# One decoder layer on one core: a router product in plain fp32, three weight pieces issued at another place, and seats dealt to partitions in another order

## The chip, the cores and the metric

The kernel runs on one core of one Trainium2 chip. The metric is the device time of one execution in microseconds (us), lower is better. TensorE is called PE here, VectorE DVE, ScalarE ACT, GpSimd POOL, and SyncE, whose queue issues nearly all transfers, SP. A transfer of 128 partitions is shared out over the core's 16 DMA engines.

## The reference

One layer over 512 tokens of width 1024, all in fp32. After an attention part and a matrix memory part, the middle and the end of the layer are:

```python
mix = jnp.concatenate([y_a, y_m], axis=-1) @ w_out
x = _layer_norm(DEEPNORM_ALPHA * x + mix, ln1_g, ln1_b)
ffn = _hierarchical_moe(x, rg_w, rg_b, re_w, re_b, e_gate, e_up, e_down)
x = _layer_norm(DEEPNORM_ALPHA * x + ffn, ln2_g, ln2_b)
return x + jax.nn.sigmoid(x @ ple_gate_w) * (p_i @ ple_proj_w)
```

The expert part has 32 experts in 4 groups of 8. A router with 4 + 32 = 36 columns picks for each token one group (the largest of 4 logits) and in it two experts (the two largest of 8), so 1024 pairs of token and expert are worked out. An expert is `silu(x @ gate) * (x @ up) @ down` with a hidden width of 256. Its three matrices are 3 MB together, 96 MB for all. On the inputs given, the reference's router gives the experts between 6 and 103 tokens.

## The kernel before

**Stages.** The first 260 us are projections, attention and the matrix memory. Then comes the product with `w_out` (`token_major(q, t, place)`: quarter q of the weights, tile t of 128 tokens, 12 PE instructions, each operand split into a high and a low half of the fast fp32r format, `three(...)`). `s_wot` counts its finished halves. DVE then makes LayerNorm 1 tile by tile: `mixed(t, half)` (residual and statistics), `norm_centre(t)`, `norm_scale(t)`, with the inverse root from POOL in between (`inverse`). `s_ln` counts the centre and the scale of each tile. The result is called x1 and lies in `mine`, part of the buffer `res`.

**Router.** PE turns x1 tile by tile (`turn_first(t)`, eight transposes into two PSUM banks), ACT copies each bank as the high half into `a_hi`, and DVE makes the low half (`turned_low`, in `low_first(t)`). `route(half)` multiplies with the router's weights as the stationary operand (36 columns) and 256 tokens as the moving one, three PE instructions for each of 8 blocks, so the logits come out with 36 partitions; ACT copies them (`copy_logits`) and PE turns them back (`turn_logits`). From there DVE works out the choice of experts, the place of each token among its expert's tokens, and the tables `row_got` and `row_put` of rows to gather and scatter. PE fills its idle time there with `idle_products`.

**Seats and items.** An expert's tokens sit in seats. A normal work item has 64 seats; seat n takes partition n for the first half of the token's row and partition 64 + n for the second half (2 KB each). A small item has 32 seats and takes quarters of a row. `count_c` holds the numbers 0 to 63 that `seats(number)` compares with a token's place, so column c of the table, and so partition c, gets the token with place `count_c[c]`. POOL gathers an item's rows from `x1_dram` and scatters its results to `pair_dram` with indirect transfers (41 items, 82 transfers); empty seats are left out by an index that is out of bounds.

**Expert phase.** There are 41 items, worked by PE in a fixed order (`PLACES`): `gate_up`, `turn_hidden`, `down`. An expert's weights are three pieces of 1 MB (q = 0, 1 for gate and up, q = 2 for down) in one of six slots; `load(e, s, q)` issues one, on SP's queue, which starts transfers in the order of issue. Slots 0 to 4 are filled before the router is done, from `first_items`, as the buffers that they lie over come free (`slots` lies over `w_hi` and `w_lo`, `rows_x` over `a_hi` and `a_lo`). In between SP stores the x1 tiles (`store(t)`), which the gathers read. When the order of the experts is known (`s_rows` at 3) a loop over `LOADS` issues the rest: for each expert pieces 0 and 1 when the expert that held the slot has been through `gate_up` (`s_gu`), and then piece 2 of the expert before it, after `down` of that slot's holder (`s_dn`). The first of the loop takes a slot in `pa` (slot 5) that needs no such wait.

**End.** After the last loads SP issues `pT`, `ple_proj` and the pieces of `ple_gate` on the same queue (L622 to L626), then the rows of `pair_dram` once all scatters have landed. DVE adds the two expert results to x1, makes LayerNorm 2, PE makes the gate product, and the result is stored.

Of the kernel before, what the change touches and what calls it, by code (L numbers as in the profile page):

```python
# [4 lines left out]
F32 = mybir.dt.float32  # L5
# [3 lines left out]
ALU = mybir.AluOpType  # L9
# [89 lines left out]
def hybrid_layer(nc, d, out, x1_dram, pair_dram, row_dram):  # L99
    ctx = ExitStack()  # L100
    with ctx:
# [154 lines left out]
        logit_rows = take(SEQ)[0:36, :]  # L256
# [52 lines left out]
        wr_raw = y_flat[:, GW + 1024:GW + 1024 + NK * 36].rearrange("p (k c) -> p k c", k=NK)  # L309
# [8 lines left out]
        WR_AT = 3 * GW - NK * 36  # L318
# [39 lines left out]
        s_x1t, s_x1hi, s_x1lo = sem("s_x1t"), sem("s_x1hi"), sem("s_x1lo")  # L358

        s_rc = sem("s_rc")  # L360
        s_wr, s_wrs, s_rp, s_rt, s_ra = sem("s_wr"), sem("s_wrs"), sem("s_rp"), sem("s_rt"), sem("s_ra")
# [157 lines left out]
        def _(sp):  # L519
# [48 lines left out]
            sp.wait_ge(s_yt, HM)  # L568
# [6 lines left out]
            def first_items():  # L575
# [109 lines left out]
        def _(pool):  # L685
# [88 lines left out]
            g.iota(count_c, pattern=[[1, SEATS]], base=0, channel_multiplier=0, **flags).then_inc(s_rc, 1)  # L774
# [16 lines left out]
            pool.wait_ge(s_rc, 15 + FIX)  # L791
            for q in (1, 2, 3):
                g.affine_select(out=quarter_row, in_=quarter_row, compare_op=ALU.is_gt, fill=float(q - 4), base=HALF * q,
                                pattern=[[0, 1]], channel_multiplier=-1).then_inc(s_rc, 1)
                pool.wait_ge(s_rc, 15 + FIX + q)
# [14 lines left out]
            pool.wait_ge(s_rc, 21 + FIX)  # L810
# [76 lines left out]
        def _(act):  # L887
# [186 lines left out]
            def copy_logits(half):  # L1074
                act.wait_ge(s_rp, half + 1)
                c = slice(half * 2 * P, (half + 1) * 2 * P)
                a.activation(logit_rows[:, c], bank[4][0:36, c], ACT.Copy).then_inc(s_ra, 1)

# [4 lines left out]
            for u in range(2 * NT):  # L1083
                t, half = u // 2, u % 2
                act.wait_ge(s_x1t, u + 1)
                a.activation(a_hi[:, 4 * half:4 * half + 4, t * P:(t + 1) * P],
                             turned_1[u][:, :].rearrange("p (k c) -> p k c", k=4), ACT.Copy).then_inc(s_x1hi, 1)
                if u == 1:
                    act.wait_ge(s_wr, 16)
                    act.wait_ge(s_wo, 2)  # L1090
                    a.activation(w_hi[:, WR_AT:3 * GW], wr_raw.rearrange("p k c -> p (k c)"), ACT.Copy)\
                        .then_inc(s_wrs, 1)
                if u == 5:
                    copy_logits(0)
            copy_logits(1)
# [85 lines left out]
        def _(dve):  # L1181
# [373 lines left out]
            def low_first(t):  # L1555
                for u in (2 * t, 2 * t + 1):
                    turned_low(u, turned_1, s_x1hi, s_x1lo)
# [11 lines left out]
            low_first(0)  # L1569
            dve.wait_ge(s_wrs, 1)  # L1570
            v.tensor_tensor(w_lo[:, WR_AT:3 * GW], wr_raw.rearrange("p k c -> p (k c)"),
                            w_hi[:, WR_AT:3 * GW].bitcast(F32), ALU.subtract).then_inc(s_wrs, 1)
# [5 lines left out]
            low_first(1)  # L1578
# [884 lines left out]
```

## Time and profile before

| | us |
|---|---|
| median of 3 runs | 651.04 (649.38 to 651.44) |
| the profiled execution, its own time | 649.64 |
| span of its trace, first to last instruction | 647.9 |
| PE busy | 607.1 (94%) |
| DVE busy | 360.0 (56%) |
| ACT busy | 177.6 (27%) |
| POOL busy | 167.1 (26%) |

The profiled execution takes 1.4 us less than the median and 1.7 us more than its span. Busy shares are averages over stages with different limits; in the expert phase the 16 DMA engines belong beside the five engines. Records of PE end later than the next one starts, since matmuls overlap; the pace of a stream is the distance between starts.

### The profile page before, as it was taken

What the parts mean: (1) busy time and instruction counts of PE and PEld (TensorE: products, weight loads), DVE (VectorE), ACT (ScalarE), POOL (GpSimd) and SP (SyncE); (2) the same over time, 40 slices, a digit from 0 to 9 for tenths busy, and PEclk for the clock granted to TensorE, in tenths of its full rate; (3) what the DMA queues carried; (4) which work ended last, traced back from release to release, by engine and by line L of the source; (5) the groups of instructions that cost most, each with busy time, mean ns of one, the idle gap of its engine ahead of it and who ended that gap; (6) DMA issues with size and microseconds to landing.
All of it is one profiled execution on the core that took longest, in us unless ns stands there. A gap on an engine that the chain in (4) does not pass through costs nothing.

```text
span 647.9 us, 11767 instructions
## 1 busy us (share of the span) xinstructions
PE 607.1 (94%) x4589; PEld 441.4 (68%) x4589; DVE 360.0 (56%) x862; ACT 177.6 (27%) x351; POOL 167.1 (26%) x186
## 2 busy tenths in 40 slices
PE   8999999899999998999799999986699999979996
PEld 6868989687888877887665555554455555435885
DVE  6779999678978685859662112211111121129855
ACT  4673323334244243402101111110011111235221
POOL 2419181001010010521233333332234343110100
PEclk9999999899999998999999999997899999979999
DMA  7512433004003201097998999999999999957003
GB/s 244 213 53 66 178 109 136 1 33 180 1 2 103 110 2 64 30 380 290 402 370 319 416 414 417 418 415 419 415 419 416 417 416 418 403 198 322 1 2 133
DMA packets 30013, 151.33 MB, mean 234 GB/s; under 512 B 6588, under 2 KB 6868, under 8 KB 16000
## 3 DMA queue, kind: packets, MB, share of 16 engines
q1 hardware_dynamic: 24352, 142.10, 54.9%
q0 software_dynamic: 5600, 8.42, 3.5%
q8 instruction: 38, 0.62, 0.4%
q14 instruction: 23, 0.19, 0.1%
HBM read 146.67 MB, written 12.98 MB: 246 GB/s over the span
## 4 chain that ended last, share of the span: by engine, by line
PE 56%; DVE 12%; DMA 9%; issue 4%; ACT 1%; POOL 1%; SPq 1%; DVEq 0%; ACTq 0%
PE bank L2236 13%; PE bank L1885 7%; PE bank L1887 7%; PE bank L1886 7%; PE bank L2292 7%; DMA slots<-in_w_exp_dram 5%; DMA rows_x<-in_ple_gate_dram 4%; PE bank L2252 3%; PE bank L2226 2%; PE bank L2269 1%; PE bank L2008 1%; PE bank L1980 1%; DVE res L1359 1%; PE bank L1995 1%; PE bank L2186 1%
## 5 line engine op out<-in xcount | busy, mean ns | idle before, releaser
L1787 DVE COPY rows_x<-bank 128x128 f32<-128x128 f32 (+1 forms) x41 | 10.9, 267 | 181.0 <-PE bank L2284 103.3
L1885 PE MATMUL bank<-w_hi,a_hi 128*128 128x384 f32 (+1 forms) x240 | 88.8, 370 | 1.6 <-DVE a_lo L1541 1.6
L1887 PE MATMUL bank<-w_hi,a_lo 128*128 128x384 f32 (+1 forms) x240 | 87.1, 363 | 0.0
L1886 PE MATMUL bank<-w_lo,a_hi 128*128 128x384 f32 (+1 forms) x240 | 87.1, 363 | 0.0
L1885 PE MATMUL bank<-a_hi,w_hi 128*128 128x512 f32 (+1 forms) x176 | 68.8, 391 | 2.3 <-DVE a_lo L1541 1.5
L1886 PE MATMUL bank<-a_lo,w_hi 128*128 128x512 f32 (+1 forms) x176 | 66.9, 380 | 0.0
L1887 PE MATMUL bank<-a_hi,w_lo 128*128 128x512 f32 (+1 forms) x176 | 66.9, 380 | 0.0
L837 POOL DMA_INDIRECT pair_dram<-rows_x,row_put x26 | 26.4, 1015 | 103.1 <-ACT rows_x L1110 103.1
L1885 PEld LDWEIGHTS bank<-w_hi,a_hi 128*128 128x128 f32 x240 | 45.8, 191 | 7.1 <-DVE a_lo L1541 2.0
L2236 PE MATMUL bank<-raw,rows_x 128*64 128x256 f32 x416 | 47.7, 381 | 1.9 <-DMA raw<-in_w_exp_dram 1.4
L1887 PEld LDWEIGHTS bank<-w_hi,a_lo 128*128 128x128 f32 x240 | 45.5, 190 | 4.5
L1886 PEld LDWEIGHTS bank<-w_lo,a_hi 128*128 128x128 f32 x240 | 45.6, 190 | 4.3
L1110 ACT ACTIVATE rows_x<-bank 128x512 f32<-128x512 f32 (+1 forms) x41 | 21.3, 519 | 97.0 <-PE bank L2292 72.9
L2236 PEld LDWEIGHTS bank<-raw,rows_x 128*64 128x64 f32 x416 | 29.7, 137 | 21.9 <-issue 6.1
L1105 ACT ACTIVATE pa<-bank 128x128 f32<-128x128 f32 (+1 forms) x41 | 10.6, 259 | 114.9 <-PE bank L2236 92.7
L1885 PEld LDWEIGHTS bank<-a_hi,w_hi 128*128 128x128 f32 (+1 forms) x176 | 31.9, 181 | 12.5 <-issue 2.6
L714 POOL TENSOR_TENSOR w_lo<-raw,w_hi 128x1024 fp32r<-128x1024 f32 x12 | 29.6, 2472 | 27.9 <-ACT w_hi L895 27.9
L1887 PEld LDWEIGHTS bank<-a_hi,w_lo 128*128 128x128 f32 (+1 forms) x176 | 31.8, 181 | 6.6
L1886 PEld LDWEIGHTS bank<-a_lo,w_hi 128*128 128x128 f32 (+1 forms) x176 | 31.9, 181 | 5.7
L741 POOL TENSOR_TENSOR small<-small 128x4 f32<-128x4 f32 x4 | 4.4, 1103 | 112.7 <-DVE small L1402 112.7
L819 POOL DMA_INDIRECT y<-x_dram,row_got x26 | 26.8, 1031 | 25.4 <-DVE row_put L1706 17.8
L2292 PE MATMUL bank<-raw,rows_x 128*64 128x512 f32 x104 | 26.9, 641 | 6.0 <-issue 5.5
(302 smaller groups left out, 1114.0 us busy)
## 6 DMA issues: line engine op xcount, KB each, us to landing
raw<-in_w_exp_dram SPq DMA_DIRECT2D x45, 1024.0 KB, 21.3
slots<-in_w_exp_dram SPq DMA_DIRECT2D x24, 1024.0 KB, 23.5
pa<-in_w_exp_dram SPq DMA_DIRECT2D x21, 1024.0 KB, 19.0
raw<-in_w_in_dram SPq DMA_DIRECT2D x19, 512.0 KB, 3.7
raw<-in_w_wide_dram SPq DMA_DIRECT2D x4, 1536.0 KB, 7.1
raw<-in_w_out_dram SPq DMA_DIRECT2D x4, 1024.0 KB, 7.7
rows_x<-in_w_exp_dram SPq DMA_DIRECT2D x4, 1024.0 KB, 17.7
raw<-pair_dram SPq DMA_DIRECT2D x8, 512.0 KB, 8.7
```

Source lines behind the costliest of these rows:

```text
L714: g.tensor_tensor(ring(w_lo, i), raw[:, r * PW:(r + 1) * PW], ring(w_hi, i).bitcast(F32), ALU.subtract).then_inc(s_wlo, 1)
L819: g.indirect_dma_start(out=x_got[s], out_offset=None, in_=x1_halves, in_offset=bass.IndirectOffsetOnAxis(ap=row_got[:, c:c + 1], axis=0), ...
L837: g.indirect_dma_start(out=pair_halves, out_offset=bass.IndirectOffsetOnAxis(ap=row_put[:, c:c + 1], axis=0), in_=y_out[s], in_offset=None ...
L1110: a.activation(y_out[s][:, 0:width], bank[4 + s % 2][:, 0:width], ACT.Copy).then_inc(s_outa, 1)
L1787: v.tensor_copy(ht[:, 0:width], bank[1][:, 0:width]).then_inc(s_ht, 1)
L1885: t_.matmul(o, lh, rh, start=first, stop=False)
L1886: t_.matmul(o, lh, rl, start=False, stop=False)
L1887: return t_.matmul(o, ll, rh, start=False, stop=last)
L2226: mm = t_.transpose(bank[2 + s % 2][:, c * P:(c + 1) * P], x_got[s][:, c * P:(c + 1) * P], ident[:, :])
L2236: mm = t_.matmul(gu_bank[par][f * SEATS:(f + 1) * SEATS, 0:2 * P], xt[par][:, at_:at_ + SEATS], expert_rows(s, q)[:, c, f * 2 * P:(f + 1) ...
L2252: mm = t_.matmul(o, xt[par][:, at_:at_ + HALF], cols, start=q == 0 and c == 0, stop=q == 1 and c == 3)
L2292: mm = t_.matmul(bank[4 + par][half * SEATS:(half + 1) * SEATS, :], ht[:, f * SEATS:(f + 1) * SEATS], expert_rows(s, 2)[:, 2 * half + f, : ...
```

## The change

1. **Router.** The transposed x1 is copied once by ACT into `x1_t` (in `rows_x`, where `a_hi` lies) without halves; DVE's `low_first` and the split of the router's weights go. `route(t)` works on one tile of 128 tokens in plain fp32, with the tokens as the stationary operand (128 columns) and the 36 router columns as the moving one. The logits come out with tokens on partitions, so `copy_logits` and `turn_logits` go.
2. **Order on PE and DVE.** The four remaining `token_major` products come before all transposes. The scale of the last tile is made in two halves, each with its own count in `s_ln`, and the last tile's two halves are turned separately.
3. **Order on SP.** The down pieces of slots 4, 2 and 3 are issued earlier, among the x1 stores; piece 0 of slot 4 now waits for all four router products, and the first expert of the loop gets piece 2 right behind its pieces 0 and 1. The router's weights go into `pa` and no longer wait for `s_yt`.
4. **Seats.** `count_c` is filled by two iotas through a rearranged view. In each block of 32 partitions, the eight groups of four partitions get the places 0 to 7 in rising order, 8 to 15 in falling order, 16 to 23 in rising, 24 to 31 in falling: place 0 on partition 0, place 1 on partition 4, place 7 on 28, place 8 on 29, place 15 on 1, place 16 on 2.

```diff
-        logit_rows = take(SEQ)[0:36, :]
-        wr_raw = y_flat[:, GW + 1024:GW + 1024 + NK * 36].rearrange("p (k c) -> p k c", k=NK)
+        wr_raw = pa[:, 2048:2048 + NK * 36].rearrange("p (k c) -> p k c", k=NK)
+        x1_t = rows_x[:, 0:NK * SEQ].rearrange("p (k t) -> p k t", k=NK)
...
-            sp.wait_ge(s_yt, HM)
             sp.dma_start(wr_raw, d["w_router"]).then_inc(s_wr, 16)
...
+                sp.wait_ge(s_yt, HM)
+                load(SLOTS, SLOTS, 2)
                 def store(t):
-                    sp.wait_ge(s_ln, 2 * t + 2)
+                    sp.wait_ge(s_ln, 2 * t + (3 if t == NT - 1 else 2))
...
+                sp.wait_ge(s_wo, 2)
+                load(2, 2, 2)
                 store(1)
+                load(3, 3, 2)
                 sp.wait_ge(s_wot, 2 * NT)
                 load(2, 2, 0)
+                store(2)
                 load(2, 2, 1)
-                store(2)
                 load(3, 3, 0)
                 store(3)
                 load(3, 3, 1)
-                sp.wait_ge(s_rp, 2)
-                for s in (2, 3):
-                    load(s, s, 2)
-                for q in range(3):
-                    load(SLOTS, SLOTS, q)
+                load(SLOTS, SLOTS, 1)
+                sp.wait_ge(s_rp, NT)
+                load(SLOTS, SLOTS, 0)
...
-                    if i:
-                        m = LOADS[i - 1]
-                        if BEHIND[m] is not None:
-                            sp.wait_ge(s_dn, LAST[BEHIND[m]] + 1)
-                        load(before, SLOT[m], 2)
+                    if BEHIND[n] is None:
+                        load(e, SLOT[n], 2)
+                    elif BEHIND[LOADS[i - 1]] is not None:
+                        sp.wait_ge(s_dn, LAST[BEHIND[LOADS[i - 1]]] + 1)
+                        load(before, SLOT[LOADS[i - 1]], 2)
...
-            g.iota(count_c, pattern=[[1, SEATS]], base=0, channel_multiplier=0, **flags).then_inc(s_rc, 1)
+            dealt = count_c.rearrange("p (h a b r) -> p r h a b", h=2, a=8, b=2)
+            g.iota(dealt[:, 0], pattern=[[HALF, 2], [1, 8], [16, 2]], base=0, channel_multiplier=0, **flags)\
+                .then_inc(s_rc, 1)
+            g.iota(dealt[:, 1], pattern=[[HALF, 2], [-1, 8], [16, 2]], base=15, channel_multiplier=0, **flags)\
+                .then_inc(s_rc, 1)
...
+            dve.wait_ge(s_ln, 2 * NT - 1)
+            dve.wait_ge(s_rs, NT)
+            scale_half(0)
+            scale_half(1)
...
-            def route(half):
-                pe.wait_ge(s_x1lo, 4 * half + 4)
-                c = slice(half * 2 * P, (half + 1) * 2 * P)
+            def route(t):
+                if t == 0:
+                    pe.wait_ge(s_wr, 16)
+                pe.wait_ge(s_x1v, 2 * t + 2)
                 for k in range(NK):
-                    mm = three(bank[4][0:36, c], wr_hi[:, k, :], wr_lo[:, k, :], a_hi[:, k, c], a_lo[:, k, c],
-                               k == 0, k == NK - 1)
+                    mm = t_.matmul(bank[4][:, t * 36:(t + 1) * 36], x1_t[:, k, t * P:(t + 1) * P], wr_raw[:, k, :],
+                                   start=k == 0, stop=k == NK - 1)
                 mm.then_inc(s_rp, 1)
...
-            token_major(1, 2, 2).then_inc(s_wot, 1)
+            for t in (2, 3):
+                token_major(1, t, 2).then_inc(s_wot, 1)
+                token_major(3, t, 3).then_inc(s_wot, 1)
             turn_first(0)
-            token_major(3, 2, 3).then_inc(s_wot, 1)
-            token_major(1, 3, 2).then_inc(s_wot, 1)
             turn_first(1)
-            token_major(3, 3, 3).then_inc(s_wot, 1)
+            route(0)
             turn_first(2)
-            pe.wait_ge(s_wrs, 2)
-            route(0)
+            route(1)
+            route(2)
             turn_first(3)
-            turn_logits(0)
-            route(1)
-            turn_logits(1)
+            route(3)
```

Two places of the built program show where instructions now stand. First PE at the end of the router, before the change: `res` is x1, `ident` the identity of a transpose, `pa` the logits that ACT copied, and 36x256 a product with 36 router columns and 256 tokens.

```order
L2134 MATMUL bank7<-ident,res 128x128 [waits s_ln]
L2134 MATMUL bank7<-ident,res 128x128 x3
L2134 MATMUL bank3<-ident,res 128x128 x4
L2160 MATMUL bank0<-ident,pa 128x36 [waits s_ra]
L2160 MATMUL bank0<-ident,pa 128x36
L1885 MATMUL bank4<-a_hi,w_hi 36x256 [waits s_x1lo]
L1886 MATMUL bank4<-a_lo,w_hi 36x256
```

The last seven rows of PE's router after the change, up to the idle products; the products read the weights from `pa` and x1 from `rows_x`.

```order
L2148 MATMUL bank7<-ident,res 128x128 [waits s_ln]
L2148 MATMUL bank7<-ident,res 128x128 x3
L2148 MATMUL bank3<-ident,res 128x128 [waits s_ln]
L2148 MATMUL bank3<-ident,res 128x128 x3
L2140 MATMUL bank4<-pa,rows_x 128x36 [waits s_x1v]
L2140 MATMUL bank4<-pa,rows_x 128x36 x7
L2167 MATMUL bank3<-a_lo 128x512 x25
```

The last product now waits for ACT's copy (`s_x1v`), not for DVE's low half (`s_x1lo`); it is eight products of 36 columns, not 24 of 256, and no transposes follow it. The last tile's transposes wait twice.

Next SP's issues between the first store of x1 and the first piece that needs the experts' order, before the change (`raw` holds slots 0 and 1, `slots` 2 and 3, `rows_x` and `y` slot 4).

```order
L586 DMA x1_dram<-res 128x1024 [waits s_ln]
L573 DMA slots<-in_w_exp_dram 128x2048 [waits s_wot]
L573 DMA slots<-in_w_exp_dram 128x2048
L586 DMA x1_dram<-res 128x1024 [waits s_ln]
L573 DMA slots<-in_w_exp_dram 128x2048
L586 DMA x1_dram<-res 128x1024 [waits s_ln]
L573 DMA slots<-in_w_exp_dram 128x2048
L573 DMA slots<-in_w_exp_dram 128x2048 [waits s_rp]
L573 DMA slots<-in_w_exp_dram 128x2048
L573 DMA rows_x<-in_w_exp_dram 128x2048 x2
L573 DMA y<-in_w_exp_dram 128x2048
L607 TENSOR_LOAD order [waits s_rows]
```

The same stretch of SP after the change, from the first weight piece behind the six of slots 0 and 1.

```order
L571 DMA y<-in_w_exp_dram 128x2048 [waits s_yt]
L586 DMA x1_dram<-res 128x1024 [waits s_ln]
L590 DMA gn_half<-in_ln2_gb_dram 4x512
L571 DMA slots<-in_w_exp_dram 128x2048 [waits s_wo]
L586 DMA x1_dram<-res 128x1024 [waits s_ln]
L571 DMA slots<-in_w_exp_dram 128x2048
L571 DMA slots<-in_w_exp_dram 128x2048 [waits s_wot]
L586 DMA x1_dram<-res 128x1024 [waits s_ln]
L571 DMA slots<-in_w_exp_dram 128x2048 x2
L586 DMA x1_dram<-res 128x1024 [waits s_ln]
L571 DMA slots<-in_w_exp_dram 128x2048
L571 DMA rows_x<-in_w_exp_dram 128x2048
```

Three pieces now stand ahead of the wait for `s_wot`, and one piece, not five, stands behind the wait for the router's products.

## Rows read from the trace of the kernel before

**Rows 1.** The page, 40 slices of 16.2 us: granted clock and DMA share, in tenths.

```profile
PEclk9999999899999998999999999997899999979999
DMA  7512433004003201097998999999999999957003
```

**Rows 2.** Chain that ended last, whole span: start, us, what.

```profile
551.59 28.72 DMA rows_x<-in_ple_gate_dram
```

**Rows 3.** Windows: length, busy of PE, PEld, DVE, ACT, POOL; clock, DMA share, GB/s.

```profile
301.00:306.00 5.00, 4.32 (x27) 3.48 (x26) 4.90 (x9) 1.09 (x2) 1.51 (x1) 1.00 0.21 54
...
340.00:344.00 4.00, 4.00 (x39) 2.47 (x34) 0.29 (x2) 0.53 (x2) 1.00 (x1) 1.00 0.43 102
344.00:561.00 217.00, 202.56 (x2238) 117.89 (x2240) 41.05 (x118) 31.25 (x79) 73.92 (x73) 0.97 1.02 415
561.00:580.00 19.00, 14.36 (x175) 7.42 (x164) 1.68 (x7) 4.41 (x8) 3.56 (x4) 0.84 0.57 229
...
595.00:598.00 3.00, 2.02 (x9) 1.65 (x10) 2.96 (x5) 1.24 (x1) 0.00 (x0) 1.00 0.24 101
```

**Rows 4.** DVE in order of time: start, us, line, operation [idle before].

```profile
296.85 1.28 DVE L1541 TENSOR_TENSOR a_lo<-bank,a_hi 128x512 fp32r<-128x512 f32 x2
...
301.48 1.27 DVE L1528 SCALAR_TENSOR_TENSOR res<-res,small,pa 128x1024 f32<-128x1024 f32 x1
302.67 0.68 DVE L1512 SCALAR_TENSOR_TENSOR res<-res,bank 128x512 f32<-128x512 f32 x1
...
304.00 1.27 DVE L1535 SCALAR_TENSOR_TENSOR res<-res,small,pa 128x1024 f32<-128x1024 f32 x1
...
306.39 0.68 DVE L1512 SCALAR_TENSOR_TENSOR res<-res,bank 128x512 f32<-128x512 f32 x1
...
308.14 1.28 DVE L1528 SCALAR_TENSOR_TENSOR res<-res,small,pa 128x1024 f32<-128x1024 f32 x1
309.93 1.28 DVE L1535 SCALAR_TENSOR_TENSOR res<-res,small,pa 128x1024 f32<-128x1024 f32 x1 [0.52 <-POOL small L803]
...
317.74 0.31 DVE L1614 TENSOR_TENSOR pa<-bank,pa 128x144 f32<-128x144 f32 x1 [3.86 <-PE bank L2160]
```

**Rows 5.** PE in order of time, same columns.

```profile
294.53 1.03 PE L2134 MATMUL bank<-ident,res 128*128 128x128 f32 x8
...
311.27 1.09 PE L2134 MATMUL bank<-ident,res 128*128 128x128 f32 x8 [1.72 <-DVE res L1535]
...
317.39 0.31 PE L2160 MATMUL bank<-ident,pa 36*128 36x36 f32 x2 [0.47 <-ACT pa L1077]
```

**Rows 6.** ACT in order of time, same columns.

```profile
311.96 1.09 ACT L1086 ACTIVATE a_hi<-bank 128x512 fp32r<-128x512 f32 x2 [1.99 <-PE bank L2134]
```

**Rows 7.** Two streams of short PE work elsewhere, in order of time.

```profile
19.58 0.44 PE L1932 MATMUL bank<-ident,raw 36*128 36x36 f32 x4
...
255.47 2.40 PE L2028 MATMUL bank<-pa,res 128*128 128x129 f32 x20
```

**Rows 8.** Issues of POOL and SP in order of time, same columns.

```profile
329.38 1.26 POOL L819 DMA_INDIRECT y<-x_dram,row_got  x1 [17.81 <-DVE row_put L1706]
...
332.45 0.91 SPq L573 DMA_DIRECT2D pa<-in_w_exp_dram  x2
342.16 2.05 SPq L573 DMA_DIRECT2D raw<-in_w_exp_dram  x2
344.39 0.33 SPq L573 DMA_DIRECT2D pa<-in_w_exp_dram  x1
...
347.49 1.20 SPq L573 DMA_DIRECT2D pa<-in_w_exp_dram  x2
350.92 0.33 SPq L573 DMA_DIRECT2D raw<-in_w_exp_dram  x1
...
357.96 2.06 SPq L573 DMA_DIRECT2D raw<-in_w_exp_dram  x2
```

**Rows 9.** DMA queues: packets, MB, share of 16 engines.

```profile
q0 software_dynamic: 5600, 8.42, 3.5%
```

More of the change, by code:

```diff
@@ L790, in _ @@
             g.memset(quarter_row, -4.0).then_inc(s_rc, 1)
-            pool.wait_ge(s_rc, 15 + FIX)
+            pool.wait_ge(s_rc, 16 + FIX)
             for q in (1, 2, 3):
@@ L1073, in _ @@
             y_high(7)
-            def copy_logits(half):
-                act.wait_ge(s_rp, half + 1)
-                c = slice(half * 2 * P, (half + 1) * 2 * P)
-                a.activation(logit_rows[:, c], bank[4][0:36, c], ACT.Copy).then_inc(s_ra, 1)
             def ple_out(u):
@@ L1085, in _ @@
                 act.wait_ge(s_x1t, u + 1)
[L1086 to L1095, printed above, removed]
+                a.activation(x1_t[:, 4 * half:4 * half + 4, t * P:(t + 1) * P],
+                             turned_1[u][:, :].rearrange("p (k c) -> p k c", k=4), ACT.Copy).then_inc(s_x1v, 1)
             act.wait_ge(s_rt, RT_GROUP)
@@ L1553, in mixed, with scale_half @@
                     norm_variance(t, s_bn, 3 * t + 2, s_ve)
-            def low_first(t):
-                for u in (2 * t, 2 * t + 1):
-                    turned_low(u, turned_1, s_x1hi, s_x1lo)
+            def scale_half(half):
+                t, c = NT - 1, slice(half * 512, (half + 1) * 512)
+                v.scalar_tensor_tensor(out=mine[:, t, c], in0=mine[:, t, c], scalar=rs8[:, t:t + 1], in1=ln_b[:, c],
+                                       op0=ALU.mult, op1=ALU.add).then_inc(s_ln, 1)
             mixed(0, 0)
@@ L1609, in top @@
                 settle()
-            dve.wait_ge(s_rp, 3)
+            dve.wait_ge(s_rp, NT)
             dve.wait_ge(s_rb, 16)
-            dve.wait_ge(s_rc, 20 + FIX)
-            step(v.tensor_tensor(logit, bank[0][:, 0:NT * 36].rearrange("p (t c) -> p t c", t=NT),
+            dve.wait_ge(s_rc, 21 + FIX)
+            step(v.tensor_tensor(logit, bank[4][:, 0:NT * 36].rearrange("p (t c) -> p t c", t=NT),
                                  r_bias.unsqueeze(1).broadcast_to([P, NT, 36]), ALU.add))
@@ L2155, in route @@
                 mm.then_inc(s_rp, 1)
-            def turn_logits(half):
-                pe.wait_ge(s_ra, half + 1)
-                for t in (2 * half, 2 * half + 1):
-                    mm = t_.transpose(bank[0][:, t * 36:(t + 1) * 36], logit_rows[:, t * P:(t + 1) * P],
-                                      ident[0:36, 0:36])
-                if half:
-                    mm.then_inc(s_rp, 1)
-            def turn_first(t):
-                pe.wait_ge(s_ln, 2 * t + 2)
-                turn_tile(t, turned_1, s_x1t, s_x1lo)
@@ L2170, in _ @@
-            token_major(1, 2, 2).then_inc(s_wot, 1)
+            def turn_first(t):
+                for half in range(2):
+                    pe.wait_ge(s_ln, 2 * t + 2 + (half if t == NT - 1 else 0))
+                    for k in range(4):
+                        mm = t_.transpose(turned_1[2 * t + half][:, k * P:(k + 1) * P],
+                                          mine[:, t, (4 * half + k) * P:(4 * half + k + 1) * P], ident[:, :])
+                    mm.then_inc(s_x1t, 1)
+            for t in (2, 3):
+                token_major(1, t, 2).then_inc(s_wot, 1)
+                token_major(3, t, 3).then_inc(s_wot, 1)
@@ L2203, in _ @@
             places()
-            idle_products(bank[3], a_hi[:, 2, :], 11)
+            idle_products(bank[3], a_lo[:, 7, :], 11)
             def tables(ready, count):
@@ L2298, in run @@
                     tables(4, FIXED)
-                    idle_products(bank[3], a_hi[:, 2, :], 24)
+                    idle_products(bank[3], a_lo[:, 7, :], 24)
                     tables(TB_FIXED + 3, REST)
-                    idle_products(bank[3], a_hi[:, 2, :], 4)
+                    idle_products(bank[3], a_lo[:, 7, :], 4)
                     turn_tokens(0, 0)
```

26 lines of the change are left out of this document (7 added, 19 removed).

## The prediction

> **What bounds the kernel now.** I read the page's slices first. The DMA share is at nine tenths or more from 356 to 567 us, and the clock dips in the slices from 437 to 470 and from 567 to 583 us [rows 1]. So the expert phase has two candidates, PE and the 16 DMA engines, and the chain of waits says which one decides its end: a load of `ple_gate`, issued at 551.59, lands 28.72 us later, at 580.3, and the end of the layer follows from it [rows 2]. The windows say why it took that long. From 344 to 561 us the DMA share is 1.02, so the queue is never empty; PE is busy for 202.6 of these 217 us and so has 14.4 us to spare [rows 3]. The end of the phase is therefore the first late transfer plus all bytes behind it, and moves with whatever moves that queue.
>
> Two things in the windows are not bytes. Between 340 and 344 us the share is 0.43: the queue runs dry once, since SP waits until 342.16 for PE to free a slot [rows 3, 8]. And at the end, from 561 to 580 us, it is 0.57: a queue that had been full drains over 19 us. Elsewhere a queue without gathers in front of it ends sharply: from 595 to 598 us the mean is 0.24, so 0.7 us of work and then nothing [rows 3]. At 561 us some engines are done and others have 19 us left: in the expert phase they got unequal shares, and a load has landed only when the slowest engine's part has.
>
> Ahead of the expert phase the bound is another one, the path from the last projection over LayerNorm 1 and the router to the tables. DVE scales the last tile from 309.93 to 311.21, PE turns it at 311.27, ACT copies until 313.05, then come DVE's low halves, 24 product passes, ACT's copy and two transposes at 317.39, and DVE reads the logits at 317.74 [rows 4 to 6]. What is saved here moves the tables, the order, SP's release at 332.45 and PE's first item by the same amount.
>
> **The router, term 1.** DVE first. At 296.85 it makes low halves of x1 [rows 4]; now tile 2 starts there. The steps, as distances between starts in rows 4: first half of a tile 304.00 - 302.67 = 1.33, second half with its variance 308.14 - 306.39 = 1.75, centre 302.67 - 301.48 = 1.19, a scale 1.2, from the last centre to its scale 309.93 - 308.14 = 1.79. So 296.85 + 1.33 + 1.75 = 299.9 (centre 2), 301.1 (tile 3, first half), 302.5 (scale 2), 303.7 (tile 3, second half), 305.4 (centre 3), 307.2 (scale, now two halves of about 0.65): the halves of x1 are ready at 307.9 and 308.5, where the whole was at 311.21. This needs the last projection by 303.7. PE had three of the four left at 294.53; 36 instructions at 0.23 (128x512 fp32r) end at 302.8 plus 0.3, so the cover is half a microsecond, and each tenth beyond it would be paid in full.
>
> PE from 302.8: a turned tile takes 0.87 (1.03 for eight, less the last one's tail) [rows 5], ACT 1.09 for its two copies [rows 6]. A product of tokens times router has 8 blocks, and a plain fp32 product runs as two passes (the 20 records of L2028 are ten products), so 16 passes a tile, each with 128 stationary columns and 36 moving ones. No row has just that. The nearest is L1932, 128 stationary and 36 moving columns in fp32: four take 0.44 us, and two of the same kind take 0.31 (L2160), so one more costs 0.065 [rows 5, 7]. Bounds: nothing at all below, and above 2.40 / 20 = 0.12, the pass of L2028, which streams 129 columns [rows 7]. I take 0.065, so 1.04 a tile. PE then does turn 0 and 1 until 304.5, route 0 until 305.6, turn 2 until 306.5, route 1 and 2 until 308.6, turn 3 until 309.5; ACT has copied its second half at 310.3; route 3 with its tail ends at 311.6, and DVE reads the logits at 311.7, which is **6.0 us** sooner than 317.74. With 0.12 a pass the same walk gives 2.6, with free passes 7.6.
>
> A rule stands against this. The Trainium skill, "TensorE: Matmul & The Clock Gate", section "LDWEIGHTS (loading the stationary operand)", says that a weight load takes its columns divided by 1.2 GHz whatever its rows; and its section on weight-path modes leaves fp32 out of the fast load. By that, 107 ns a pass for 128 columns, the walk would give 3.4 us, an estimate, and the sum below 636.5. The passes of L1932 have 128 fp32 columns too and follow one another at 65 ns, so I stay with the row.
>
> **The queue, terms 2 and 3.** Term 1 shifts the whole expert phase. The three down pieces issued sooner are not a term: all fifteen pieces of slots 0 to 4 were in before SP's release at 332.45 and are again, and the queue, at a share of 0.21 between 301 and 306 before, now works through [rows 3]. The x1 stores stand behind more pieces of 2.5 us (1.05 MB at 415 GB/s), and the gathers wait for them: busy until about 302 before, plus the three down pieces, plus three more pieces and two stores of half a piece is 302 + 7.5 + 7.5 + 2.5 = 319.5 for the last store. The first gather, 329.38 before, will want it at 323.4 [rows 8]: a cover of 4 us.
>
> What does count is the first loop expert's third piece. Before, SP issued two pieces of `pa` at 332.45, and the third only at 344.39, behind two waits for PE [rows 8]. Now it fills the hole before 342: 4.00 x (1 - 0.43) = 2.3 us [rows 3]. Not all of it is kept. Five pieces issued from 342.16 to 348.4 and one at 350.92 are 6 x 2.5 = 15 us of work, done near 359 with the gathers between them, and the next is issued at 357.96, when PE lets it [rows 8]: the queue had a microsecond or two in hand there, so a piece less leaves it nearly dry. Between 0 and 2.3 I take **1.5 us**.
>
> Term 3 is the uneven end. If all 16 engines finished together, the last byte would land earlier by the idle share of that window, 19 x (1 - 0.57) = **8.2 us** (8.4 measured against the full 1.02) [rows 3]. What is uneven there is not the weights: 128 equal rows each, and loads alone end sharply. It is the gathers and scatters. Their queue moves 8.42 MB [rows 9], just the 1024 pairs with 4 KB in and 4 KB out (8.39 MB), half of what 41 full items would. The seats filled are always the lowest, and the reference's experts have 6 to 103 tokens, so the rows of low partitions are full in nearly every item and the highest of each 32 seldom. The new order spreads any number of tokens over the eight groups of four partitions to within one. The bounds are 0 (an engine's share does not hang on the partition) and 8.4; since nothing else uneven is left, I take 8.2.
>
> The Trainium skill, "DMA: Bandwidth & Descriptors", section "The descriptor swizzle", says that an engine serves groups of four neighbouring partitions, 32 apart. With the reference's token counts this gives, as an estimate, a slowest engine 9.8 us above the mean before and 0.3 after; the sum would be 632.7. No trace here names an engine.
>
> PE has the room for terms 2 and 3: 9.7 of its 14.4 spare us [rows 3]. Behind the phase every step hangs on landings of this queue (the embedding on `ple_proj`, ACT on `ple_gate`, the pair rows on the last scatter, whose weights are in it too) and moves along. DVE's dropped low halves and split of the router's weights cost nothing further; the second iota on POOL stands in a stretch where POOL waits for DVE.
>
> **Sum.** 6.0 + 1.5 + 8.2 = 15.7; 649.64 - 15.7 = 633.9, so **634 us**. It is made against the profiled execution; the median of the runs shown, 651.04, is 0.2% above that.
>
> **The rivals.**
> - *The unevenness is not the seats'.* If an engine's share does not follow the partition, term 3 is gone: 642. For it: no row names an engine. Against: the sharp ends elsewhere. Chance 0.10.
> - *PE becomes the bound.* At a mean clock of 0.97, 217 us hold 13 us at the lower level, 1.2 GHz, which cost 6.5 us of PE work [rows 3]; these dips follow its waits for weights. Doubled, PE needs 202.6 + 6.5 = 209.1 of the 207.3 us left: about 636. For it: PE waits as long as DMA binds. Against: fewer late pieces, fewer waits. Chance 0.08.
> - *The clock falls in the router.* From 302.8 PE has only transposes and short passes. At 1.2 GHz its turns and passes take twice as long, the logits come at 319, term 1 is -1.5: 641. Against: the clock stays full there now, with gaps of 1.7 us [rows 1, 5]. Chance 0.06.
> - *Slower: passes that do not overlap.* If each pass waits for its own weights, 64 passes lie on the path. From 0.34 us a pass, all 15.7 us and 0.3% more are gone (17.7 us over four tiles, 4.4 each on top of 1.04); at 0.4 it is 655. Against: five times the pace of rows 7. Chance 0.03.
>
> **How the numbers follow.** The forecast has 0.70; no change at all I leave 0.03. Its own bounds are 2.6 to 7.6, 0 to 2.3 and most of 8.4, so 631 to 639; rivals 1 and 3 lie at 641 and 642. From 630.5 to 641.5 leaves out the slower case, part of rival 1 and the chance that two terms fail together, some 2 in 10. A measurement of this kernel can tell a change from none at about 0.3%, 2 us: faster 0.93, within it 0.03, slower 0.04.
>
> **What would show it.** DVE's first read of logits near 312; 16 passes a tile at 0.065; SP's release near 326; three `pa` pieces in one row there; a DMA share that falls from 1.0 to 0 within 3 us at its end; the second `ple_gate` piece landing near 565; ACT's rounding right behind it. Wrong it would be if the share again sags over 15 us or more, if PE shows long rows at a low clock while the queue is short of work, or if the gathers wait for the stores.

## The result, and the profile after

The changed kernel takes 644.62 us (median of 7 runs, 640.67 to 646.80), the kernel before 649.76 (median of 7 beside it). The ratio is 0.9907, 95% interval 0.9885 to 0.9930: 5 us faster by the medians and 6 by the ratio, where the prediction said 634 and a range of 630.5 to 641.5. The profiled execution took 646.80, the slowest of the seven; its span is 645.0.

The page, the granted clock and the DMA share in 40 slices, now of 16.1 us:

```profile
PEclk8999999999999998999699999997989999989999
DMA  6621515004001400189959999999999999968003
```

The clock reads 0.6 in the slice from 306 to 322 us, where [rows 1] has 0.9, and the DMA share 0.5 in the one behind it. The windows (columns as in [rows 3]):

```profile
306.00:312.00 6.00, 6.00 (x56) 5.88 (x54) 3.61 (x6) 2.07 (x5) 3.27 (x2) 1.00 1.01 424
312.00:318.00 6.00, 5.31 (x27) 4.91 (x26) 0.00 (x0) 1.19 (x2) 0.00 (x0) 0.51 1.01 421
318.00:324.00 6.00, 6.00 (x20) 4.93 (x20) 4.55 (x26) 0.33 (x2) 0.00 (x0) 0.63 1.02 428
324.00:330.00 6.00, 5.85 (x53) 4.44 (x52) 3.89 (x19) 1.37 (x2) 0.00 (x0) 1.00 0.59 249
330.00:335.00 5.00, 5.00 (x23) 4.13 (x23) 4.48 (x29) 0.00 (x0) 2.59 (x3) 1.00 0.12 31
...
344.00:372.00 28.00, 27.67 (x310) 15.93 (x309) 5.08 (x15) 4.12 (x10) 8.24 (x9) 1.00 0.97 363
...
565.00:569.00 4.00, 3.41 (x88) 2.35 (x82) 0.57 (x3) 1.17 (x3) 0.98 (x1) 1.00 1.01 418
569.00:573.00 4.00, 2.15 (x18) 0.98 (x19) 0.01 (x1) 0.39 (x1) 1.96 (x2) 0.82 0.84 348
573.00:577.00 4.00, 4.00 (x9) 1.75 (x8) 0.73 (x1) 1.91 (x1) 0.00 (x0) 0.75 0.26 104
```

From 312 to 324 us the clock is near half, in the middle of the router path. From 324 to 335 us the DMA share is 0.59 and then 0.12: all early pieces are in, and SP still waits for its release. At the end the share goes from full to a quarter in 8 us, where it sagged over 19 [rows 3].

DVE in order of time: its last residual row of tile 1, the scale halves of the last tile, and the first read of the logits.

```profile
293.68 0.69 DVE L1504 SCALAR_TENSOR_TENSOR res<-res,bank 128x512 f32<-128x512 f32 x1 [1.30 <-PE bank L1876]
...
308.78 1.41 DVE L1549 SCALAR_TENSOR_TENSOR res<-res,small,pa 128x512 f32<-128x512 f32 x2 [0.52 <-POOL small L808]
318.79 0.31 DVE L1603 TENSOR_TENSOR pa<-bank,pa 128x144 f32<-128x144 f32 x1 [8.60 <-PE bank L2140]
```

PE from the first turned tile (L2148 turns, L2140 is the router's product, L2167 the idle products):

```profile
304.29 1.91 PE L2148 MATMUL bank<-ident,res 128*128 128x128 f32 x16
306.15 1.95 PE L2140 MATMUL bank<-pa,rows_x 128*128 128x36 f32 x16
307.93 1.07 PE L2148 MATMUL bank<-ident,res 128*128 128x128 f32 x8
308.84 3.85 PE L2140 MATMUL bank<-pa,rows_x 128*128 128x36 f32 x32
312.50 1.95 PE L2148 MATMUL bank<-ident,res 128*128 128x128 f32 x8
315.13 3.63 PE L2140 MATMUL bank<-pa,rows_x 128*128 128x36 f32 x16 [0.69 <-ACT rows_x L1086]
318.56 7.73 PE L2167 MATMUL bank<-a_lo 128*128 128x512 f32 x25
```

Sixteen passes take 1.78 us between starts (307.93 - 306.15), so 0.11 a pass, and the last tile's sixteen take 3.6: that is the lower clock. SP's release with three `pa` pieces and what it issues behind, and the load of the chain of waits:

```profile
334.87 1.42 SPq L571 DMA_DIRECT2D pa<-in_w_exp_dram  x3
344.56 2.05 SPq L571 DMA_DIRECT2D raw<-in_w_exp_dram  x2
349.89 1.20 SPq L571 DMA_DIRECT2D pa<-in_w_exp_dram  x2
353.32 9.09 SPq L571 DMA_DIRECT2D raw<-in_w_exp_dram  x3
362.59 0.37 SPq L571 DMA_DIRECT2D pa<-in_w_exp_dram  x1
```

```profile
550.03 27.71 DMA rows_x<-in_ple_gate_dram
```

The release is at 334.87, 2.4 us later than before [rows 8], and the load lands at 577.74 instead of 580.31 [rows 2].

For what follows every profiled execution is cut at the same four events. M is the start of DVE's fourth residual row (293.68 above, 292.08 before), up to which all these kernels do the same work. Then come DVE's first read of the logits, SP's release, and the landings of the 16 parts of the last early `ple_gate` load (their mean, and how far the last lies behind it, from the marks in the trace). "Clock" says when the clock records show the lower level, 1.2 GHz, between 300 and 330 us.

```
kernel         M       logits-M  release-logits  mean landing  last part    clock at 1.2 GHz
                                                 -release      -mean
before         292.08  25.66     14.71           239.2         8.7          -
after          293.68  25.11     16.08           239.0         3.9          312.2-322.4
snake_only     290.07  27.23     14.69           239.7         2.6          312.4-315.8
plain_seats    290.69  22.47     15.90           238.5         8.1          313.4-316.8
route_early    291.85  24.52     16.72           238.6         2.5          311.1-321.3
clock_fill     293.46  23.92     14.71           239.2         2.9          -
after_again    295.33  22.47     15.93           238.6         2.8          318.5-321.9
pa_late        293.42  24.45     16.75           239.3         2.7          312.6-322.9
fill_lean      290.32  22.96     15.87           239.0         2.8          313.1-316.5
no_gather      293.12  22.47     14.73           231.5         2.3          -
turn_sooner    292.81  21.48     14.71           238.7         3.0          -
lean_18        291.23  23.39     14.69           238.7         2.7          313.5-316.9
nine_18        292.54  23.65     15.98           239.2         2.9          322.6-326.0
```

From the last landing to the end of the span it is 67.2 to 67.9 us in all of these but after_again (69.2, with a fall of the clock at 588 us). So the numbers of a row and these 67 us add up to the span, and each term of the change has a column of its own.

The clock also falls in the router of the kernel before. snake_only has that router, with its products of 256 columns, and the clock fell in the last of them; the window from 312 to 314 us:

```profile
312.00:314.00 2.00, 2.00 (x12) 1.69 (x13) 0.00 (x0) 0.00 (x0) 0.00 (x0) 0.59 0.99 418
```

Its logits come 27.23 us after M, 1.6 later than the 25.66 of the profile of before, whose clock stayed full there. A fall in the router is therefore no mark of the new router, and two profiles compare in this column only where the clock did the same in both.

### The profile page after: what moved, and what is told of

Read it like the earlier page. It is cut to its first block, busy times and chain, and to the rows that moved or that the text cites. A ratio compares the mean times of both kernels' runs of the same rounds, so it can differ in the third digit from the quotient of the medians.

```text
span 645.0 us, 11780 instructions
## 1 busy us (share of the span) xinstructions
PE 608.4 (94%) x4601; PEld 444.9 (69%) x4601; DVE 355.5 (55%) x854; ACT 176.5 (27%) x348; POOL 167.9 (26%) x187
## 4 chain that ended last, share of the span: by engine, by line
PE 62%; DVE 9%; DMA 7%; issue 4%; ACT 1%; POOL 1%; SPq 0%; DVEq 0%; ACTq 0%
PE bank L2217 13%; PE bank L1874 8%; PE bank L1875 8%; PE bank L1876 8%; PE bank L2273 7%; DMA rows_x<-in_ple_gate_dram 4%; PE bank L2233 3%; DMA raw<-in_w_exp_dram 3%; PE bank L2167 2%; PE bank L2207 2%; PE bank L2250 2%; PE bank L2140 1%; PE bank L1997 1%; PE bank L1969 1%; DVE res L1351 1%
## 5 line engine op out<-in xcount | busy, mean ns | idle before, releaser
L1874 PE MATMUL bank<-a_hi,w_hi 128*128 128x512 f32 x160 | 64.9, 405 | 3.4 <-DVE a_lo L1185 2.2
L1876 PE MATMUL bank<-a_hi,w_lo 128*128 128x512 f32 x160 | 63.2, 395 | 0.0
L1875 PE MATMUL bank<-a_lo,w_hi 128*128 128x512 f32 x160 | 62.9, 393 | 0.0
L1874 PEld LDWEIGHTS bank<-a_hi,w_hi 128*128 128x128 f32 x160 | 30.5, 191 | 12.6 <-DVE a_lo L1185 2.6
L1876 PEld LDWEIGHTS bank<-a_hi,w_lo 128*128 128x128 f32 x160 | 30.3, 190 | 6.7
L1875 PEld LDWEIGHTS bank<-a_lo,w_hi 128*128 128x128 f32 x160 | 30.5, 191 | 5.9
```

The lines of the kernel that those rows point to most:

```text
L1874: t_.matmul(o, lh, rh, start=first, stop=False)
L1875: t_.matmul(o, lh, rl, start=False, stop=False)
L1876: return t_.matmul(o, ll, rh, start=False, stop=last)
```

## The experiments

**Theories.** Mine, after the first profile: the seats gave most of their term, and the router gave little, because its passes cost 0.11 and not 0.065 us and because the clock fell in the middle of them, which also holds up the idle products behind. The rival: the release does not matter, the gain and the shortfall both lie in the expert phase. A second rival: the new seats cost as much as they give, and the gain is the router's.

**snake_only** is the kernel before with only the two iotas of the diff for `count_c`.

> The kernel before with the new seat order alone. My theory (the shortfall is the router, and the seats gave most of what they had): DVE's first read of the logits stays near 317.7 and SP's release near 332.4 us, and the last piece of ple_gate lands 4 to 5 us sooner than before, since in the changed kernel the share at the end fell over 6 us where it fell over 18: about 645, a ratio of 0.993. The prediction's term taken whole would be 8.2 us: 641.5, 0.987. The rival (the new order costs packets in pieces of 2 KB as much as its evenness gives, and the gain of the change is the router's): 649 to 650, ratio 1.00.

Measured 643.31 (6 runs), ratio 0.9889 (0.9856 to 0.9923). **plain_seats** is the changed kernel without them:

```diff
-            dealt = count_c.rearrange("p (h a b r) -> p r h a b", h=2, a=8, b=2)
-            g.iota(dealt[:, 0], ...)
-            g.iota(dealt[:, 1], ...)
+            g.iota(count_c, pattern=[[1, SEATS]], base=0, ...)
```

> The changed kernel with the old seat order. My theory: the seats are all or nearly all of the measured 5 to 6 us, so 649 to 650 here, a ratio to the kernel before near 1.00, with a DMA share that sags over some 18 us at its end. The rival (the gain is the router's and the early third piece's): 645 or less, ratio 0.99.

Measured 646.62 (12 runs, 644.12 to 649.41), ratio 0.9949 (0.9926 to 0.9972). The windows at the end, first of plain_seats, then of snake_only:

```profile
561.00:565.00 4.00, 3.56 (x87) 2.48 (x88) 0.35 (x2) 0.82 (x2) 0.98 (x1) 1.00 0.82 339
565.00:569.00 4.00, 1.31 (x20) 0.60 (x20) 0.22 (x1) 0.77 (x2) 1.33 (x2) 1.00 0.52 213
569.00:573.00 4.00, 2.65 (x3) 1.17 (x4) 0.00 (x0) 0.00 (x0) 0.64 (x1) 0.54 0.32 129
573.00:577.00 4.00, 4.00 (x7) 1.73 (x6) 1.97 (x1) 3.22 (x2) 0.00 (x0) 0.60 0.45 150
```

```profile
561.00:565.00 4.00, 3.67 (x80) 2.41 (x82) 0.36 (x2) 1.42 (x3) 0.98 (x1) 1.00 1.02 412
565.00:569.00 4.00, 2.08 (x36) 0.80 (x28) 0.22 (x1) 0.77 (x2) 1.35 (x2) 1.00 1.01 418
569.00:573.00 4.00, 3.78 (x9) 1.82 (x10) 0.00 (x0) 1.51 (x1) 0.62 (x1) 1.00 0.55 226
573.00:577.00 4.00, 4.00 (x10) 1.71 (x9) 3.06 (x2) 3.11 (x4) 0.00 (x0) 1.00 0.38 141
```

With the old seats the share sags from 561 us on; with the new ones it is full until 569 and gone 4 us later (the 0.38 and 0.45 at the end are the next loads). In the table the last part lies 8.1 to 8.7 us behind the mean with the old seats, 2.3 to 3.9 with the new ones, whatever else changes. So the seats are worth 5 to 6 us, and the rival that they cost what they give falls. But plain_seats is not 1.00 either: there the router path was 3.2 us shorter. My expectation for it missed by 3 us, as the profile I had made it from had lost that gain to the clock. Its PE and DVE rows show the path at full clock:

```profile
309.34 1.07 PE L2144 MATMUL bank<-ident,res 128*128 128x128 f32 x8
311.15 1.98 PE L2136 MATMUL bank<-pa,rows_x 128*128 128x36 f32 x16 [0.74 <-ACT rows_x L1082]
312.95 7.53 PE L2163 MATMUL bank<-a_lo 128*128 128x512 f32 x25
```

```profile
313.16 0.31 DVE L1599 TENSOR_TENSOR pa<-bank,pa 128x144 f32<-128x144 f32 x1 [5.96 <-PE bank L2136]
```

Sixteen passes again in 1.8 us, and the idle products behind them, 25 in 7.5 us, caught the lower clock.

**route_early** moves a tile's turn and product ahead of the last projections:

```diff
-            for t in (2, 3):
-                token_major(1, t, 2).then_inc(s_wot, 1)
-                token_major(3, t, 3).then_inc(s_wot, 1)
+            token_major(1, 2, 2).then_inc(s_wot, 1)
             turn_first(0)
+            token_major(3, 2, 3).then_inc(s_wot, 1)
+            token_major(1, 3, 2).then_inc(s_wot, 1)
+            route(0)
+            token_major(3, 3, 3).then_inc(s_wot, 1)
             turn_first(1)
-            route(0)
```

> The changed kernel with one tile's turn and product (2.7 us of PE work) ahead of the last projection pieces, so that after them 8.1 us of short PE work follow, where it was 10.8. My theory (PE work bounds the router path, 0.112 us a pass, and the clock halves after some 8 us of turns and short passes alone): the clock stays full until the last product, DVE reads the logits near 316, SP's release comes near 330.5 where it was 334.9, and the time falls by 3 to 4 us to 640-641. The rival (the release does not matter, the queue in the expert phase has its own end): release sooner, time within 1 us of 644.6.

Measured 643.23 (6 runs), ratio 0.9891 (0.9856 to 0.9926). The clock fell all the same inside the router, at 311.1 us, and DVE waited 1.6 us for the late projection. In this execution, then, 2.7 us less of turns and passes in a row did not hold the clock.

**clock_fill** puts idle products between the turns and the passes:

```diff
             route(0)
+            idle_products(bank[0], a_lo[:, 7, :], 3)
             turn_first(2)
             route(1)
+            idle_products(bank[0], a_lo[:, 7, :], 3)
             route(2)
             turn_first(3)
+            idle_products(bank[0], a_lo[:, 7, :], 4)
             route(3)
```

> The changed kernel with ten products of 512 columns, whose result nothing reads, between the router's turns and passes (3, 3 and 4). My theory (the clock halves because PE has only turns and short passes): they cost 0.23 us each, 2.3 in all and some of it in a wait, but the granted clock stays at 1.00 from 304 to 325; the logits are read near 317.5, 1.3 sooner than in the changed kernel, and the places no longer wait for half-speed products: release near 332.3, time 642 to 643. The rival (the clock falls there for another reason, such as the full DMA queue): the clock still falls near 312, the logits come after 320 and the time is 646 or more.

Measured 643.25 (6 runs, 640.94 to 643.35), ratio 0.9878 (0.9844 to 0.9911). Its PE rows around the last tile (L2156 are the idle products):

```profile
313.56 1.07 PE L2148 MATMUL bank<-ident,res 128*128 128x128 f32 x8
314.38 1.15 PE L2156 MATMUL bank<-a_lo 128*128 128x512 f32 x4
315.38 1.97 PE L2140 MATMUL bank<-pa,rows_x 128*128 128x36 f32 x16
317.18 5.96 PE L2156 MATMUL bank<-a_lo 128*128 128x512 f32 x25
```

The last sixteen passes take 1.8 us and the 25 idle products 6.0: full clock, logits 23.92 after M, release 14.71 after them, as expected. It is one profile, though: no_gather and turn_sooner kept the clock through the router without such products, so this one doesn't show that they are what kept it.

**after_again** is the changed kernel once more.

> The changed kernel itself, once more. My theory by now: from the moment DVE takes the last row of tile 1 (M, its fourth residual row), the logits come 22.5 us later where the clock stays full through the router, and 25.1 where it halves before the last product; SP's release 38.4 or 41.2 us after M; the end of the run is always the release plus 239 us to the mean landing of ple_gate, plus the tail (2.5 to 4 us), plus 67.3. If the fall of the clock is a matter of the execution, single times again spread over 640 to 647; the median should be 643 to 645, ratio 0.99. The rival (the fall is the rule in this kernel and the first profile was typical): 645 to 647.

Measured 643.91 (6 runs, 640.58 to 646.10), ratio 0.9890 (0.9858 to 0.9922). This time the clock fell only behind the router: 22.47 as in plain_seats. So the fall is a matter of the execution, and so are 2 to 4 us of the time: the fall inside the router costs 2.0 to 2.6 us (24.45 and 25.11 against 22.47), and a fall that reaches the idle products another 1.2 to 2.0, since the products that count the seats stand behind them on PE.

**pa_late** puts the third piece back:

```diff
-                    if BEHIND[n] is None:
-                        load(e, SLOT[n], 2)
-                    elif BEHIND[LOADS[i - 1]] is not None:
-                        ...
+                    if i:
+                        ...
+                        load(before, SLOT[m], 2)
```

> The changed kernel with the third piece of the first loop expert issued where it was before, behind two waits for PE. My theory: the early piece buys nothing, since the pieces behind it are issued when PE frees their slots, at the same distance from the release in both kernels, and the queue then runs shallow (363 GB/s from 344 to 372 where it was 403): mean landing again 239 to 240 us after the release, time within 1 us of the changed kernel beside it. The prediction's term: 1.5 us slower than that one; at most 2.3.

Measured 644.17 (6 runs), ratio 0.9902 (0.9867 to 0.9937), 0.3 us above after_again beside it. Its SP rows:

```profile
334.62 0.91 SPq L571 DMA_DIRECT2D pa<-in_w_exp_dram  x2
344.34 2.05 SPq L571 DMA_DIRECT2D raw<-in_w_exp_dram  x2
346.57 4.30 SPq L571 DMA_DIRECT2D pa<-in_w_exp_dram  x3
353.11 9.09 SPq L571 DMA_DIRECT2D raw<-in_w_exp_dram  x3
362.38 0.33 SPq L571 DMA_DIRECT2D pa<-in_w_exp_dram  x1
```

Counted from the release, the `raw` pieces are issued at 9.72 and 18.49 us here, at 9.69 and 18.45 in the changed kernel, the next `pa` piece at 27.76 and 27.72. All of them wait for PE to free a slot, so one piece more in front only leaves the queue short of work behind it. From the release to 372 us both move the same; first the changed kernel, then pa_late:

```profile
335.00:372.00 37.00, 36.20 (x417) 21.49 (x418) 8.85 (x35) 4.40 (x11) 11.90 (x13) 1.00 0.96 359
335.00:372.00 37.00, 36.19 (x422) 21.52 (x420) 8.74 (x34) 4.39 (x11) 11.87 (x13) 1.00 0.92 358
```

The mean landing lies 239.3 us behind the release, against 238.5 to 239.2 in its neighbours: the term is worth 0.1 to 0.8 us, which the times cannot tell from nothing.

**no_gather** moves next to nothing in the gathers (of small items too), so the experts work on other rows and the time is not one of the layer:

```diff
-                                     bounds_check=2 * SEQ - 1, oob_is_err=False).then_inc(s_got[s], 16)
+                                     bounds_check=0, oob_is_err=False).then_inc(s_got[s], 16)
```

> The changed kernel with the gathers' bound set so that they move next to nothing: the experts work on other rows than the reference's, and 4 MB of the rows' 8 are not moved, the scatters are. It asks what the uneven rest is, the 5 to 6 us between the first and last part of ple_gate with the new seats. If it is still the rows of the pairs, it shrinks to about half, 2.5 to 3 us; if it is something else that is uneven, it stays at 5 to 6 us.

One run: 633.88. The end of its queue:

```profile
555.00:560.00 5.00, 4.35 (x101) 2.84 (x104) 0.58 (x3) 1.21 (x3) 0.98 (x1) 1.00 0.98 410
560.00:565.00 5.00, 4.37 (x21) 1.89 (x14) 1.36 (x1) 3.17 (x3) 1.96 (x2) 1.00 0.36 140
```

The 16 parts spread over 4.6 us, against 4.9 to 6.2 with the gathers. So most of what is still uneven is not the gathered rows; the scatters still run here. The Trainium skill, "DMA: Bandwidth & Descriptors", section "Latency and other measured facts", says that two of the 16 engines are usually slower than the others, and calls its reason for it a guess. In the changed kernel's marks two parts do come late early on (the piece issued at 349.89: fourteen parts from 354.6 to 356.4, two at 358.5 and 358.6), but no run here names an engine, and what the rest is stays open.

**fill_lean** and **turn_sooner** look for a better order. turn_sooner changes two lines; fill_lean makes the same swap and has six idle products (two behind each of the first three products):

```diff
-            route(2)
             turn_first(3)
+            route(2)
             route(3)
```

> The changed kernel with six idle products of 512 columns in the router (two behind each of the first three passes of a tile) and the last tile turned ahead of the third tile's product, so that PE need not wait for ACT. My theory: the clock stays full, the logits come 23.0 to 23.3 us after M, the release 37.7 to 38.0 after it: 0.8 us sooner than with ten products, 642 to 643, ratio 0.987 or a little less. The rival (ten products were needed): the clock falls within the router, logits 25 us or more after M, 644 to 645.

> The changed kernel with the last tile's turn ahead of the third tile's product, and nothing else: PE need not wait 0.7 us for ACT. My theory: PE's work bounds the router path, so the logits come 21.7 us after M (the last row of tile 1 on DVE) where the clock stays full, 24 or more where it falls; release 36.4 to 40 after M; time 643 to 644, or 641 to 642 if the clock mostly holds. The rival (DVE's norm of the last tile bounds it): logits at 22.5 as before.

fill_lean: 641.36 (6 runs, 639.55 to 642.77), ratio 0.9863 (0.9832 to 0.9894). turn_sooner: 641.02 (6 runs, 639.44 to 643.10), ratio 0.9854 (0.9829 to 0.9879). PE and DVE of turn_sooner:

```profile
309.68 1.07 PE L2148 MATMUL bank<-ident,res 128*128 128x128 f32 x8
310.59 3.66 PE L2140 MATMUL bank<-pa,rows_x 128*128 128x36 f32 x32
314.08 5.96 PE L2167 MATMUL bank<-a_lo 128*128 128x512 f32 x25
```

```profile
314.29 0.31 DVE L1603 TENSOR_TENSOR pa<-bank,pa 128x144 f32<-128x144 f32 x1 [4.97 <-PE bank L2140]
```

PE goes from the last turn through 32 passes without a wait, and the logits come 21.48 us after M: PE's work bounds this path, not DVE's norm. In the profiled execution the clock held without any filler, so these 641.0 are the swap's 1.0 us and some luck with the clock; the interval lies below that of the first comparison, but overlaps after_again's. In fill_lean the last pass was through at 313.07, just ahead of a fall at 313.1, and the logits came 22.96 us after M.

**lean_18** and **nine_18** are fill_lean with 18 instead of 25 idle products behind the router, nine_18 with nine in it.

> The kernel with six idle products in the router and 18 instead of 25 idle products ahead of the products that count the seats. In its first form the clock fell just behind the router and these 25 took 7.1 us where they take 5.8, so that the release came 15.8 us after the logits instead of 14.6. My theory: with 18 the seat products need not wait for them even at half clock: release 14.6 to 14.8 us after the logits in either case, about 37.7 after M, time 640.5 to 641.5. The rival (fewer products let the clock fall longer, and the tables behind become slower): 15.5 or more after the logits, 642 or more.

> As the kernel with 18 idle products ahead of the seat products, but with nine (three, three, three) in the router. If six were too few to keep the clock, this one keeps it more often: logits 23.6 to 23.9 us after M, release 38.3, time 641 to 642. If six do as well, it is 0.7 us slower than that one.

lean_18: 642.85, ratio 0.9883 (0.9861 to 0.9906). nine_18: 642.12 (638.85 to 645.48), ratio 0.9862 (0.9824 to 0.9900). lean_18's release did come 14.69 us after the logits although the clock was low from 313.5 to 316.9, as my theory had it; but its clock fell before the last passes were through (logits 23.39), and the time is not better than fill_lean's. nine_18 lost 1.3 us behind the logits with a fall at 322.6. The number of fillers does not decide it in these runs.

## Why the prediction was wrong

**The frame held.** The end of the phase moves with SP's release, and nothing behind it shrinks by itself: 238.5 to 239.7 us to the mean landing, then the uneven part, then 67.3. The direction was right; the size was not: 15.7 us forecast, 5 to 6 measured.

**Term 1 failed, twice.** First the step "I take 0.065, so 1.04 a tile". The passes take 0.11, and 64 of them at 0.046 more are 2.9 us, which is the term's whole shortfall at full clock: 6.0 forecast, 25.66 - 22.47 = 3.2 measured. I had called the short transposes of L1932 the nearest row because they have 128 stationary and 36 moving columns; but theirs is a stationary operand of 36 rows, and the router's has 128, like the transposes of L2134 in [rows 5], whose eight take 1.03 with their tail. The rule that I set aside (the Trainium skill, "TensorE: Matmul & The Clock Gate", section "LDWEIGHTS (loading the stationary operand)") gives 107 ns a pass and gave 3.4 us for the term, close to the 3.2. Its clause that rows do not matter is not what those short transposes show, which follow one another at 0.065 us.

Second, "the clock stays full there now" was no evidence: it was one execution of the kernel before, and in snake_only the clock of the same router fell. Of the five profiles with the changed router as it stands, the clock fell inside it in two (after, pa_late), just behind it in two (plain_seats, after_again) and in one not at all (no_gather). That rival had 0.06, and gave the fall to the new router alone. In the first profile, against one with a full clock, term 1 was 25.66 - 25.11 = 0.55, and the release even came later, as the idle products at half clock held up the seat products: 40.37 us from M to the release before, 41.19 after, and 38.37 to 38.40 where the clock fell only behind the passes. With a fall inside the router on both sides, snake_only against after and pa_late, it is 2.1 to 2.8. So the pass was priced wrong, and the rest of this term is the luck of single executions with the clock; how often it falls in either kernel no run shows.

**Term 2** was 1.5 and measures 0.1 to 0.8. The step that failed is to keep 1.5 of the 2.3: "a piece less leaves it nearly dry" was right, and with the later issues paced by PE the queue lost behind 344 us what it had gained ahead of it.

**Term 3** was 8.2 and measures 8.7 - 3.9 = 4.8 in the changed kernel's first profile, 5.6 to 6.2 in the other kernels with new seats and all their gathers. The mechanism was right; "nothing else uneven is left" was not: some 2.5 to 3 us remain, and most of it stays without the gathers.

**The sum, by measured terms,** is 3.2 + 0.4 + 5.8 = 9.4 where the clock holds until the idle products are through: 649.6 - 9.4 = 640.2, near the fastest runs (640.58, 640.67), of which there is no profile. With a fall inside the router it is -0.8 (40.37 - 41.19) + 0.4 + 5.8 = 5.4: 644.2. The profiled execution adds 1.6 us up to M, and its last part lies 1 us further behind the mean than the others': 646.8. The 1.6 are luck: after a late load of the input and a fall of the clock at 11.8 us this execution is 3.1 us behind near 27 us (plain_seats, the same up to there, is 0.2 behind), and it makes up half of that by 124 us, where the kernel before has a fall of its own at 116.6. clock_fill, after_again and pa_late have the early fall too, and M is 293.4 or more in these four.

"PE becomes the bound" did not happen as told: from 372 to 561 us the share of after is 1.01 or 1.02 in every window. Only between 344 and 372 us PE sets the pace. "The unevenness is not the seats'" is ruled out by snake_only and plain_seats.

## What to carry to other kernels

Price a new PE stream by a row that agrees in all three sizes, rows and columns of the stationary operand and moving columns; when a row and a rule disagree, look for a second row before setting the rule aside. Before a difference between two profiles is put down to the change, compare the granted clock of that stage in both: a fall cost 1.6 us in the old router and 2.0 to 2.6 in the new one. Taking work off two engines gives the third its turn: here PE's own passes and turns became the path, and the cheapest gain was to swap two of its steps so that it never waits. A transfer that is issued sooner is worth something only if what is issued behind it is not paced by something else.

## What the runs showed that I had not expected

- PE was busy without a gap from 304 to 312 us and its clock was halved at 312.2 all the same. Where the clock falls differs between executions of one kernel (after at 312.2, after_again at 318.5) and of one router (snake_only at 312.4, before not at all).
- A DMA share of 0.97 can mean 363 GB/s (344 to 372 us), where 1.01 meant 418 (565 to 569 us): the share counts a packet's whole time, and a packet of 8 KB took 0.35 us there and 0.32 from 372 to 400 us. In the first stretch a weight piece landed 10 us after its issue, in the second 18, so the slower packets are those of the shorter queue. Share and GB/s have to be read together.
- The new seats alone (643.3) did as well as the whole change (643.9 and 644.6). The rest of the change is worth 3.3 us alone (plain_seats, 1.8 to 4.8 by its interval), but nothing that the medians show on top of the seats. The parts don't add up in the medians as they do in the table; falls of the clock cost enough to hide the rest, but whether they do in most executions stays open.
